# Channel blocks of the first layer: shifts and scales fetched two blocks at a time, four blocks modulated before the rest, filter steps placed elsewhere

### Which function is being tuned?

```python
shift, scale, gate = jnp.split(mod, 3, axis=-1)      # mod = silu(c) @ w_mod[l] + b_mod[l]
h = x * (1 + scale) + shift
proj = h @ p['w_in'][l]
hy_in, da_q, da_k, ... = jnp.split(proj, IN_SPLITS, axis=-1)
filt = hyena_filters(n, ...)     # hid @ w3, times exp(-t * exp(log_decay))
y_hy = hyena(hy_in, p['hy_conv_w'][l], p['hy_conv_b'][l], filt, p['hy_skip'][l])
```

### Which lines change?

The modulation weights are fetched in pairs of channel blocks, the shifts and the scales of two blocks together; x comes in between. `ht` of a block waits for the shifts and scales of its own pair (at least the first two pairs) instead of all 16 groups. Blocks 0 to 3 and two `two` steps stand ahead of the last two `pmrow`. Filter step 1 stands between `two` steps; filter steps 2, 3 and 4 stand behind `ldec` 1, `conv` 1 and `conv` 2. The padded condition vector `cpad` no longer shares memory with `Wl`; the first two weight tiles are split at `ht` 2 instead of `ht` 0; the third weight tile is requested in the opening transfers.

```diff
-        s = f[:1] + [("lam", 0), ("ldec", 0)] + f[1:4] + rows[:1] + f[4:5] + rows[1:2] + p[:1] + f[5:6] + p[1:2]
-        s += rows[2:3] + f[6:7] + p[2:3] + rows[3:] + p[3:]
-        s += start_steps([], {}) + [("ldec", 1)]
-        s += [("conv", c) for c in range(CT)] + f[7:]
+        h, t = [("ht", c) for c in range(KD)], [("two", c) for c in range(KD)]
+        s = f[:1] + [("lam", 0), ("ldec", 0)] + f[1:2] + rows[:1] + f[2:3] + rows[1:2] + p[:2]
+        s += h[:4] + t[:2] + rows[2:3] + f[3:4] + t[2:3] + p[2:3] + h[4:6] + t[3:4] + rows[3:] + t[4:5] + p[3:]
+        s += h[6:7] + t[5:6] + h[7:] + t[6:] + [("ldec", 1)]
+        s += f[4:5] + [("conv", 0), ("conv", 1)] + f[5:6] + [("conv", 2)] + f[6:7] + [("conv", 3)] + f[7:]
...
-        table[l, STEPS[l].index(("ht", 0))] = 2
+        table[l, STEPS[l].index(("ht", 2 * (l == 0)))] = 2
...
-        cpad = sb("cpad", [128, KD, 32], over=Wl_at)
+        cpad = sb("cpad", [128, KD, 32], over=work_at + 4 * 6416)
...
-            for g in range(KD):
-                sp.dma_start(pmod_w[g], A["w_mod"][0, 2 * g:2 * g + 2].rearrange("m p k n -> p m k n")).then_inc(pmod_here[g], 16)
+            def modulation_columns(pair):
+                for g in range(2):
+                    m = KD * g + 2 * pair
+                    sp.dma_start(pmod_w[2 * pair + g], A["w_mod"][0, m:m + 2].rearrange("m p k n -> p m k n"))\
+                      .then_inc(pmod_here[2 * pair + g], 16)
+            modulation_columns(0)
+            modulation_columns(1)
+            load_x(0, ((slice(0, D // 2), x_here),))
             weight(0)
             weight(1)
-            load_x(0, ((slice(0, D // 2), x_here), (slice(D // 2, D), x_rest)))
+            modulation_columns(2)
+            load_x(0, ((slice(D // 2, D), x_rest),))
+            modulation_columns(3)
+            weight(2)
...
-                            if i == 1:
-                                act.wait_ge(*after("ss_ready", l, 2 * KD))
-                            else:
+                            act.wait_ge(*after("ss_ready", l, 2 * KD if l else max(8, 4 * (i // 2) + 4)))
+                            if i > 1:
                                 act.wait_ge(*after("h_lo", l, i - 1))
...
-                            m = 4 * i + j
+                            m = KD * (j // 2) + 2 * i + j % 2
...
-                        if i == 0:
-                            dve.wait_ge(*after("ss_ready", l, 2 * KD))
                         if i % 2 == 0:
+                            dve.wait_ge(*after("ss_ready", l, 2 * KD if l else max(8, 2 * i + 4)))
                             dve.wait_ge(*filled(l, kind, i))
```

More of the change, by code:

```diff
@@ L840, in _ @@
                     for n in range(len(owned(*tile)) if tile else 0):
-                        if TILE_AT[(l, *tile)] + n >= 2:
+                        if TILE_AT[(l, *tile)] + n >= 3:
                             weight(TILE_AT[(l, *tile)] + n)
```

### What did one profiled run look like?

One profiled execution on the slowest core, in us unless ns is written; L12 is line 12 of the kernel. 1 busy time (PEld: TensorE's weight loads), 2 busy tenths in 40 slices (PEclk: granted clock), 3 DMA queues, 4 the chain that ended last, 5 costly groups with the idle time before them and its releaser, 6 DMA issues.

```text
span 1843.5 us, 28600 instructions
## 1 busy us (share of the span) xinstructions
PE 1772.4 (96%) x11632; PEld 1586.4 (86%) x11632; DVE 1138.1 (62%) x1626; ACT 695.1 (38%) x1189; POOL 482.2 (26%) x234
## 2 busy tenths in 40 slices
PE   6999999999999999999889999999999999999997
PEld 4788799878898888999876979998888898889997
DVE  7498894455454444577877989925543544435755
ACT  5324312444244455322264332224442454542223
POOL 0100033221242212467301000422122421225563
PEclk9999999999999999999999999999999999999999
DMA  9111122111211111353621111212121111114431
GB/s 352 34 58 35 35 92 75 54 50 56 69 36 53 39 53 58 126 194 124 246 92 35 47 46 66 84 47 63 47 67 59 51 54 39 42 54 157 168 109 69
DMA packets 51124, 149.03 MB, mean 81 GB/s; under 512 B 9707, under 2 KB 13931, under 8 KB 50353
## 3 DMA queue, kind: packets, MB, share of 16 engines
q1 hardware_dynamic: 47394, 133.05, 21.9%
q10 hardware_dynamic: 3600, 14.16, 2.2%
HBM read 140.59 MB, written 6.59 MB: 80 GB/s over the span
## 4 chain that ended last, share of the span: by engine, by line
PE 71%; DVE 18%; issue 5%; ACT 2%; POOL 2%; DMA 1%; SPq 1%; ACTq 0%; DVEq 0%; POOLq 0%
PE PS L890 9%; PE PS L891 8%; PE PS L895 8%; PE PS L910 7%; PE PS L916 6%; PE PS L911 6%; PE PS L1011 5%; PE PS L1000 4%; PE PS L1024 4%; PE PS L1208 2%; PE PS L1042 2%; PE PS L1045 2%; DVE Wl L1717 1%; POOL Wl L2170 1%; DVE work L1690 1%
## 5 line engine op out<-in xcount | busy, mean ns | idle before, releaser
L2170 POOL TENSOR_TENSOR Wl<-W,Wh 128x1024 fp32r<-128x1024 f32 (+3 forms) x176 | 368.0, 2092 | 1203.7 <-ACT Wh L1332 1203.7
L890 PE MATMUL PS<-Hh,Wh 128*128 128x320 f32 x1472 | 440.5, 314 | 14.5 <-ACT Wh L1332 9.1
L891 PE MATMUL PS<-Hl,Wh 128*128 128x320 f32 x1472 | 436.1, 311 | 0.0
L890 PEld LDWEIGHTS PS<-Hh,Wh 128*128 128x128 f32 x1472 | 278.8, 189 | 30.9 <-issue 18.3
L1696 DVE TENSOR_REDUCE st<-PS 128x1 f32<-128x640 f32 (+1 forms) x160 | 114.9, 718 | 287.2 <-PE PS L1024 184.2
L891 PEld LDWEIGHTS PS<-Hl,Wh 128*128 128x128 f32 x1472 | 279.1, 190 | 0.0
L1332 ACT ACTIVATE work<-PS 128x640 f32<-128x640 f32 (+8 forms) x276 | 171.1, 628 | 259.8 <-PE PS L895 87.4
L895 PE MATMUL PS<-Hh,Wl 128*128 128x320 f32 x1472 | 231.0, 309 | 1.5 <-POOL Wl L2170 1.5
L895 PEld LDWEIGHTS PS<-Hh,Wl 128*128 128x128 f32 x1472 | 219.6, 188 | 2.0 <-POOL Wl L2170 2.0
L1332 ACT ACTIVATE Wh<-W 128x1024 fp32r<-128x1024 f32 (+3 forms) x208 | 186.6, 900 | 79.7 <-PE PS L895 26.5
L910 PE MATMUL PS<-Hh,Wh 128*128 128x320 f32 x544 | 168.8, 324 | 1.9 <-ACT Wh L1332 0.8
(11 more groups left out here) (283 smaller groups left out, 3155.5 us busy)
## 6 DMA issues: line engine op xcount, KB each, us to landing
W<-in_w_in SPq DMA_DIRECT2D x132, 512.0 KB, 3.5
W<-in_w_branch SPq DMA_DIRECT2D x48, 256.0 KB, 2.7
work<-in_w_mod_rows ACTq DMA_DIRECT2D x23, 512.0 KB, 3.9
W<-in_w_out SPq DMA_DIRECT2D x16, 512.0 KB, 5.8
pmod_w<-in_w_mod SPq DMA_DIRECT2D x5, 1024.0 KB, 12.0
late_modulation_w<-in_w_mod_rows SPq DMA_DIRECT2D x5, 512.0 KB, 6.9
x_mid<-work SPq DMA_DIRECT2D x1, 2560.0 KB, 8.5
work<-x_mid SPq DMA_DIRECT2D x1, 2560.0 KB
```

The lines of the kernel that those rows point to most:

```text
L890: pe.matmul(out, Wh[:, b, kk, :], xh[:, kk, t], start=kk == 0, stop=False)
L891: pe.matmul(out, Wh[:, b, kk, :], xl[:, kk, t], start=False, stop=False)
L2170: return pool.tensor_tensor(out, in_, high.bitcast(f32), ALU.subtract)
```

### How long did it take before?

| what | value |
|---|---|
| time, median of 3 | 1843.54 us (1841.28 to 1843.94) |
| profiled execution | 1845.36 us, span 1843.5 us, granted clock 0.989 |
| TensorE busy in the span | 1772.4 us, 96% |
| TensorE busy in 0-10, 10-20, 20-30, 30-40 us | 4.94, 4.27, 9.77, 6.26 us |
| TensorE busy in 40-50, 50-60, 60-70, 70-80 us | 9.41, 10.00, 7.85, 10.00 us |
| DMA in 10-20, 20-30, 30-40, 40-50 us | 415, 407, 391, 218 GB/s |
| granted clock in 40-50 us | 0.83 |
| first matmul of `two`, end of the last | 39.42 us, about 58.1 us |
| one `pmrow`, 64 matmuls | 1.95 us |
| filter step on VectorE, four operations | 0.69, 0.74, 0.69, 0.68 us |
| first `fdft` matmul | 79.39 us |

### What was expected?

The prediction took the opening transfers, then short hand-overs between engines, to bound the opening. Gain 4.7 less 3.7 and 1.1 us came to about nothing, with perhaps half a microsecond for the clock: 1844 us, range 1837 to 1849.

### Did it help?

About level: a run takes 0.45% more time than it did.

| | changed kernel | kernel before |
|---|---|---|
| time, median of 5 | 1850.88 us (1848.61 to 1852.97) | 1842.34 us (1841.28 to 1843.94) |
| ratio of the times | 1.0045, 95% interval 1.0033 to 1.0056 | |
| profiled execution / its span | 1849.74 / 1847.9 us | 1845.36 / 1843.5 us |
| first block's transposes | 21.52 us | 35.36 us |
| end of the last `two` | 62.3 us | 58.1 us |

The change is slower by 8.5 us in the medians. The two profiled executions are 7.4 us apart at the first filter transform and 4.4 us at their end. In this pair 3.0 us are gone again behind the first transform, and that of before ended 3.0 us above its median. Since 7.4 of the 8.5 us are there at the first transform, the loss is made in the main in the first 87 us, and it is read there.

What follows compares the result with a forecast made beforehand.

Steps and rivals of the forecast that it cites:

- After about 80 us what the opening lost or gained lasts to the end: Whole kernel: TensorE is nearly always busy after about 80 us, so the opening's gain or loss should last to the end.
- The first blocks start at about 22 us: Opening: the change lets blocks 0 to 3 start at about 22 us; before, the first could be transposed at 35.2 us.
- The last `two` ends at 53.4 us instead of 58.1, a gain of 4.7 us: End of the first two tiles: following short hand-overs with the durations of before gives 53.4 us, a gain of 4.7.
- A wait 3.7 us longer before `conv` 2, by the PSUM slots and ScalarE: Before `conv` 2: PSUM slots add waits for a decay exponential (1.14), two tile copies (2 x 0.82) and a tap (0.93).
- Filter step 4 adds 1.1 us of matmuls between `conv` 2 and 3: Between `conv` 2 and 3: filter step 4 adds 1.13 us of matmuls.
- The clock takes half a microsecond, or at worst 4 us in all (the strongest way to slower, 1848 us): `two` steps and `conv` 2: lower clock costs perhaps 0.5 us, or some 4 us, giving 1848; slower overall had chance 0.32.
- The sum 4.7 - 3.7 - 1.1: Opening to `conv` 3: gain at the last `two`, less the `conv` 2 wait and filter step 4, about nothing.

### Why was the prediction wrong?

Main cause: the changed kernel starts the first block 13.8 us earlier (21.52 instead of 35.36 us) but needs 40.8 us instead of 22.8 from there to the end of the two first tiles, so the tiles end 4.2 us later; then the stretch to the third tile (`conv` 2) is 3.8 us longer. With the new step list under the old order of the transfers, when x and all modulation columns had landed before the first block, that stretch still took 37.9 us and the kernel 1864.8 us. So some 15 of the 18 us that it grew by come with the order of the steps, not with late data.

These 18 us are not all waiting. TensorE's idle time in the stretch grew by 7.7 us (2.3 to 10.0), and its busy time by 10.3. Of that, 5.5 us is work that the old list did ahead of the first block: two groups of row matmuls (2.4 and 1.9 us) and the matmuls of one filter step (1.2). The rest, 4.8 us by subtraction, goes with the lower granted clock (0.83 instead of 0.93).

The four combinations of step list and order of transfers (both put back is the kernel before in all but the pairing of columns) show how the parts play together. Behind each time stands its ratio to the kernel before, run beside it:

| | old order of transfers | new order of transfers |
|---|---|---|
| old step list | 1841.36 us, 0.9992 | 1851.41 us, 1.0045 |
| new step list | 1864.80 us, 1.0116 | 1850.88 us, 1.0045 (the change) |

Neither part pays by itself. The new transfers put a pair of modulation columns last: it landed at 39.5 us instead of x at 35.2, and its row matmuls, copy and transpose stood in front of the first block; under the old step list the new transfers cost 10.0 us. The new step list hides that but, with its own chain, ends 0.5 us from there, within the spread of the runs.

Point by point:

- *After about 80 us what the opening lost or gained lasts to the end*: right within some us. The first transform was 7.4 us late, the median 8.5 us, but the two profiled executions ended only 4.4 us apart. The opening does not hold nearly all of TensorE's idle time: of the 71 us before the change, 17.5 lie in the first 80 us and 12.4 between 900 and 1000 us. So there is room behind in which a delay can shrink; where the 3.0 us went is not shown.
- *The first blocks start at about 22 us*: right, 21.52 us.
- *The last `two` ends at 53.4 us instead of 58.1, a gain of 4.7 us*: this is the step that failed. It ended at 62.3 us, a loss of 4.2, so the estimate was 8.9 us short. The chain was seen and most of its links were named, but they were sized too small. It begins when the third pair of columns has landed, at 30.45 us, and four links in it took longer than the same work at full clock in the kernel before. ScalarE's table load (1.28 us), which the estimate does not name, now ran at 33.32 us, behind the copy of the third group of rows and in front of the exponential that filter step 1 needs; before, it ran at 17.07 us while nothing waited for it. The third group of row matmuls took 2.4 us instead of 1.95, the transposes of block 4 took 1.34 us instead of 0.55, and the multiplications of blocks 3 and 5 some 3.3 us each instead of 1.76: these three ran wholly or in part at half clock. Together the four are 1.3 + 0.5 + 0.8 + 3.1, or 5.7 us. Without them this chain would still end at about 56.6 us, an estimate from the rows, and not at 53.4; which hand-overs the remaining 3.2 us lie in stays open. With the one filter step moved ahead, the tiles ended 3.05 us earlier and the kernel took 1847.50 us.
- *A wait 3.7 us longer before `conv` 2, by the PSUM slots and ScalarE*: right in size (3.8 us, 7.9 against 4.1), in part by luck. The exponential and the copy of `conv` 0 stood in the way as forecast. But the last wait was not for the tap and the copy of `conv` 1, which ended at 69.76 us. It was for filter step 3's matmuls, which took 2.10 us at half clock and ended at 70.25 us, where the forecast had put them inside the gap at no cost. With filter steps 2 to 4 taken out of that stretch it was 4.1 us again, and the first transform started 4.4 us earlier than in the changed kernel.
- *Filter step 4 adds 1.1 us of matmuls between `conv` 2 and 3*: right, 1.06 us.
- *The clock takes half a microsecond, or at worst 4 us in all (the strongest way to slower, 1848 us)*: the half microsecond was too small. In the chain to the end of the tiles, work at half clock cost 4.4 of the 5.7 us above. Some of this the kernel before had too: its stretch was 0.8 us longer than that of the kernel with old steps and old transfers, whose clock there was 1.00. The loss at `conv` 2 did not repeat, and that tile took 8.3 us instead of 10.1. So the clock's net share is 4.4 - 0.8 - 1.8, or about 1.8 us of the 7.4, an estimate from these rows. With TensorE kept at work in two waits the granted clock rose from 0.83 to 1.00 in 50 to 60 us, while the first transform came only 0.14 us earlier; the median fell by 2.0 us, with overlapping intervals. The time came out slower than even that case had it (1850.88 against 1848 us), by these rows more by hand-overs and by work moved into the stretch than by the clock.

The sum 4.7 - 3.7 - 1.1 became -4.2 - 3.8 - 1.1 + 1.8 (`conv` 2 at a higher clock), or 7.3 us lost against 7.4 measured at the first transform.

The Trainium skill ("ScalarE activation tables: per-element evaluation and per-set limits", What a function is on this engine) says that functions in different sets are one table load of 1283 ns apart. The traces agree: each load takes 1.28 us.

What stays open: with the old steps under the new transfers, the last pair of columns landed 4.3 us later than x did before, although the opening transfers hold only one weight tile of 0.5 MB more, which is some 1.3 us at 400 GB/s, and that tile was requested behind the last pair. In the last 5 us of these transfers (35 to 40 us) only 207 GB/s were moved. The third weight tile was moved together with the order of x and the columns in every run, so their shares are not told apart, nor was a kernel tried with filter step 1 and filter steps 2 to 4 moved together.

### What carries over to other kernels?

Bringing the first block forward by 13.8 us was worth nothing here, where the steps between the first and the last block form one chain over three engines. Compare the length of the chain from the first to the last block (22.8 us before, 40.8 after), not the start (35.4, 21.5). Before other work is put between such steps, ask for each piece what it needs on every engine, table loads and exponentials too, and whose PSUM slot it takes: a filter step on the way cost 3.4 us of kernel time here although no engine was full. When transfers are reordered, look at what stands behind the last to land: with the modulation columns last, and a third weight tile requested early, the kernel with the old steps took 10 us more than with x last. The trace put it as 4.3 us of later landing and some 4 us of row matmuls, copy and transpose behind it.

### What was not expected of the hardware?

- The granted clock stayed low for some us after short waits: the multiplications of blocks 3 and 5 followed waits of 1.09 and 2.25 us, and their matmuls of 320 columns came 0.27 us apart instead of 0.15. That is 1.2 GHz instead of 2.4. The length of the wait alone does not tell which it will be: with the new steps under the old order of the transfers, block 5 followed a wait of 2.24 us and began at full clock. The Trainium skill ("TensorE: Matmul & The Clock Gate", What's actually happening) describes the lower rate as the default that activity releases. The trace agrees in so far as the same matmuls run at 0.15 us after TensorE has been at work again.
- Filling the waits raised the clock there, but the next stretch (60 to 80 us, 0.82 and 0.84) did not profit, and of the 0.84 us gained at the end of the tiles 0.14 us was left at the first transform.
- The same kernel can spread more than another: with filter steps 2 to 4 among the multiplications ten runs lay between 1843.67 and 1851.47 us, with filter step 1 moved ahead eight runs between 1846.57 and 1848.98 us.
